# x, the weights and w_down laid out by the host in runs per partition, and the first tables ahead of the second tile of x

**Profile.** How to read it: one execution, slowest core, us unless ns; L and a number is a source line. 1 busy time by engine, 2 the same in 40 slices (tenths; PEclk the granted TensorE clock), 3 DMA queues, 4 the chain that set the end, 5 groups by cost and what they waited for, 6 DMA issues and landing times.

```text
span 1725.3 us, 33555 instructions; the slowest of 8 cores (1708.4 to 1725.3 us)
## 1 busy us (share of the span) xinstructions
PE 1609.0 (93%) x10873; PEld 795.6 (46%) x11056; DVE 1096.8 (64%) x1665; ACT 805.1 (47%) x1063; POOL 664.3 (39%) x971
## 2 busy tenths in 40 slices
PE   3899998989999967999999999999999999999996
PEld 1445454555545534444444444444444444444443
DVE  0344445665666767794794794794794794794773
ACT  0355556665666845551541541542542542542450
POOL 1000000000000225375475575575565565565534
PEclk9899999999999788999999999999999999999999
DMA  9567867877685442971531531541541541531421
GB/s 143 104 139 130 165 136 174 185 153 176 161 190 126 157 147 57 261 212 46 208 125 59 197 133 50 199 144 50 196 147 50 196 135 62 195 100 64 155 74 49
DMA packets 100107, 235.08 MB, mean 136 GB/s; under 512 B 22368, under 2 KB 70624, under 8 KB 84448
## 3 DMA queue, kind: packets, MB, share of 16 engines
q1 hardware_dynamic: 72448, 199.37, 34.9%
q0 software_dynamic: 27488, 33.56, 14.5%
HBM read 228.70 MB, written 49.28 MB: 161 GB/s over the span
## 4 chain that ended last, share of the span: by engine, by line
PE 77%; DMA 8%; issue 6%; DVE 4%; POOL 3%; ACT 2%; SPq 1%; DVEq 0%; ACTq 0%; POOLq 0%
PE pall L641 29%; PE pall L662 16%; PE pall L510 6%; PE pall L608 6%; PE pall L542 5%; PE pall L557 5%; PE pall L577 4%; DMA sb_tabA<-etab 3%; PE pall L537 3%; DMA sb_wo<-w_o 2%; POOL sb_xr L967 1%; DMA sb_xb<-x_d 1%; DVE sb_pt L871 1%; DMA sb_wu<-wup_d 1%; PE pall L532 1%
## 5 line engine op out<-in xcount | busy, mean ns | idle before, releaser
L641 PE MATMUL pall<-sb_hT,sb_wu 128*128 128x512 bf16 x2746 | 618.3, 380 | 8.5 <-DMA sb_wu<-wup_d 3.1
L641 PEld LDWEIGHTS pall<-sb_hT,sb_wu 128*128 128x128 bf16 x2816 | 274.7, 98 | 333.0 <-issue 7.2
L778 ACT ACTIVATE sb_ys<-pall,sb_cst 128x512 f32<-128x512 f32 x352 | 254.2, 773 | 305.5 <-PE pall L641 283.9
L718 ACT ACTIVATE sb_pt<-pall 128x1024 bf16<-128x1024 f32 (+1 forms) x236 | 238.4, 1016 | 189.6 <-PE pall L577 187.6
L662 PE MATMUL pall<-sb_wd,sb_gT 128*128 128x512 bf16 x1383 | 303.9, 379 | 1.4
L1033 POOL TENSOR_TENSOR sb_gT<-sb_ys 128x512 bf16<-128x512 f32 x176 | 191.9, 1091 | 128.6 <-ACT sb_ys L758 128.6
L662 PEld LDWEIGHTS pall<-sb_wd,sb_gT 128*128 128x128 bf16 x1408 | 136.6, 98 | 163.9 <-issue 2.8
L916 DVE SCALAR_TENSOR_TENSOR sb_ys<-pall,sb_cst,sb_ys 128x512 f32<-128x512 f32 x176 | 131.3, 746 | 79.4 <-ACT sb_ys L778 78.5
L758 ACT ACTIVATE sb_ys<-sb_ys 128x512 f32<-128x512 f32 x176 | 110.6, 629 | 128.5 <-POOL sb_ys L1045 126.7
L967 POOL TENSOR_TENSOR sb_xr<-sb_xr,sb_gb 128x1024 f32<-128x1024 f32 x64 | 151.3, 2363 | 43.5 <-DVE sb_xr L818 43.0
L608 PE MATMUL pall<-sb_pt,sb_ones 128*64 128x128 bf16 (+1 forms) x1488 | 163.4, 277 | 0.0
(11 more groups left out here) (75 smaller groups left out, 1524.0 us busy)
## 6 DMA issues: line engine op xcount, KB each, us to landing
sb_wu<-wup_d SPq DMA_DIRECT2D x88, 1024.0 KB, 5.0
sb_xb<-x_d SPq DMA_DIRECT2D x24, 1024.0 KB, 7.8
sb_xr<-x SPq DMA_DIRECT2D x32, 512.0 KB, 6.0
y<-sb_xr SPq DMA_DIRECT2D x31, 512.0 KB, 2.7
wup_d<-w_up POOLq DMA_DIRECT2D x11, 1024.0 KB, 22.2
sb_xb<-xT POOLq DMA_DIRECT2D x8, 1024.0 KB, 16.1
x_d<-sb_xb SPq DMA_DIRECT2D x8, 1024.0 KB, 5.5
accT_d<-sb_oT SPq DMA_DIRECT2D x64, 128.0 KB, 5.8
```

The costliest lines, as they stand in the source:

```text
L641: mm = pe.matmul(pall[:, pair_banks(u)[half], :], lhsT=wu[k % NWU][:, kc, off + half * 128:off + half * 128 + 128], rhs=hT[t % 2][:, kc, : ...
L718: act.activation(out=pt[i % NPT][:, :, lo:512], in_=pall[:, SLOT_BANK[("S", i)]:SLOT_BANK[("S", i)] + 2, lo:512], func=AF.Exp, scale=0.125 ...
L778: act.activation(out=ys[n % NY][:, half, 0:TT], in_=pall[:, pair_banks(PAIRS_T * t + i)[half], :], func=AF.Identity, scale=col(C_CW + cc * ...
```

**Timings so far.**

| what | us |
|---|---|
| time, median of 3 runs (1720.59 to 1725.7) | 1720.64 |
| profiled execution, span of its slowest core (core 6) | 1725.3 |
| PE busy | 1609.0 (93%) |
| DVE busy | 1096.8 (64%) |
| ACT busy | 805.1 (47%) |
| POOL busy | 664.3 (39%) |
| q0, the software queue (GpSimd's), packets / MB | 27488 / 33.56, 14.5% of 16 engines |

**Task.**

```python
proj = h @ w_in                                  # 1024 x 2304
oa = rms_norm(mixer_a(qa, ka, va, sinks), g_a)   # 8 heads, window of 128 keys, ALiBi, sinks
ob = rms_norm(mixer_b(qb, kb, vb), g_b)          # 8 heads, patterns (128,1),(512,4),(2048,16), merged
h = layer_norm(ALPHA * h + concat(oa, ob) @ w_o, ln1)
u = causal_dwconv(h @ w_up, conv_w, conv_b)      # 1024 x 5632, 3 taps
ff = (gelu(u[..., :2816]) * u[..., 2816:]) @ w_down
h = layer_norm(ALPHA * h + ff, ln2)
```

**Patch.** The host now stores x as [tile, partition, chunk, position], w_in as four parts, each with all 8 chunks of a partition one behind the other, w_up as [partition, group, chunk, column], and w_down as [partition, chunk, column]. A load of a tile then reads one run per partition: 16 KB for x and for the 512 columns of values, 24 KB and 8 KB for the next two parts of w_in, 16 KB for a group of w_up, 44 KB for half of w_down; before, the runs were 2 KB, 2 KB, 3 KB, 1 KB, 2 KB and 4 KB. w_in's first 1536 columns, one tile in SBUF before, are three tiles now, so that the written side is one run as well. The load of tabA is issued ahead of x tile 1. The matmuls and their order are the same.

```diff
--- before.py
+++ after.py
@@ -228,11 +228,11 @@
 
 def build_nc():
     nc = bass.Bass("TRN2", target_bir_lowering=False)
-    xT = nc.dram_tensor("xT", [D, S], F32, kind="ExternalInput").ap()
-    w_in = nc.dram_tensor("w_in", [D, 2304], F32, kind="ExternalInput").ap()
+    xT = nc.dram_tensor("xT", [NTT, 128, 8, TT], F32, kind="ExternalInput").ap()
+    w_in = nc.dram_tensor("w_in", [128, 8 * 2304], F32, kind="ExternalInput").ap()
     w_o = nc.dram_tensor("w_o", [D, D], F32, kind="ExternalInput").ap()
-    w_up = nc.dram_tensor("w_up", [D, 2 * DFF], F32, kind="ExternalInput").ap()
-    w_down = nc.dram_tensor("w_down", [DFF, D], F32, kind="ExternalInput").ap()
+    w_up = nc.dram_tensor("w_up", [128, NJ // 2, 8, 512], F32, kind="ExternalInput").ap()
+    w_down = nc.dram_tensor("w_down", [128, NJ, D], F32, kind="ExternalInput").ap()
     cst_d = nc.dram_tensor("cst", [128, NCST], F32, kind="ExternalInput").ap()
     etab_d = nc.dram_tensor("etab", [128, 16, 768], F32, kind="ExternalInput").ap()
     x = nc.dram_tensor("x", [S, D], F32, kind="ExternalInput").ap()
@@ -243,13 +243,9 @@
     x_d = nc.dram_tensor("x_d", [NTT, 128, 8, TT], BF16, kind="Internal").ap()
     wup_d = nc.dram_tensor("wup_d", [128, NJ // 2, 8, 512], BF16, kind="Internal").ap()
 
-    xT_v = xT.rearrange("(kc p) t -> p kc t", p=128)
     x_v = x.rearrange("(n p) c -> p n c", p=128)
     y_v = y.rearrange("(n p) c -> p n c", p=128)
-    w_in_v = w_in.rearrange("(kc p) c -> p kc c", p=128)
     w_o_v = w_o.rearrange("(kc p) c -> p kc c", p=128)
-    w_up_v = w_up.rearrange("(kc p) (g c) -> p g kc c", p=128, c=512)
-    w_down_v = w_down.rearrange("(j p) c -> p j c", p=128)
     v_out = v_d.rearrange("j (b p) c -> b p j c", p=128)
     v_r1 = v_d.rearrange("j (b p) c -> j p b c", p=128)
     v_r4 = v_d.rearrange("j (n p r) c -> j p n r c", p=128, r=4)
@@ -286,7 +282,9 @@
             with ExitStack() as st:
                 vB23 = [sb(st, f"vB{i}", [128, VROW], BF16) for i in range(2, 4)]
                 acc32 = sb(st, "acc32", [128, 2, S], F32)
-            w_in_bf = sb(ab, "w_in_bf", [128, 8, 1536], BF16)
+            w_val = sb(ab, "w_val", [128, 8, 512], BF16)
+            w_mid = sb(ab, "w_mid", [128, 8, 768], BF16)
+            w_end = sb(ab, "w_end", [128, 8, 256], BF16)
             qA = sb(ab, "qA", [128, 2, 4, TT], BF16)
             kA = sb(ab, "kA", [128, S], BF16)
             vA = sb(ab, "vA", [128, VROW], BF16)
@@ -530,16 +528,16 @@
                         for b in range(4):
                             for kc in range(8):
                                 mm = pe.matmul(out[:, b * 128:(b + 1) * 128], lhsT=xt[:, kc, b * 128:(b + 1) * 128],
-                                               rhs=w_in_bf[:, kc, 1152:1280], start=b == 0 and kc == 0,
+                                               rhs=w_mid[:, kc, 640:768], start=b == 0 and kc == 0,
                                                stop=b == 3 and kc == 7)
                     elif c < 4:
                         for kc in range(8):
                             mm = pe.matmul(out, lhsT=xt[:, kc, c * 128:(c + 1) * 128],
-                                           rhs=w_in_bf[:, kc, 0:512], start=kc == 0, stop=kc == 7)
+                                           rhs=w_val[:, kc, :], start=kc == 0, stop=kc == 7)
                     else:
-                        w0 = 128 * c if c < 6 else 128 * (c - 1) if c < 10 else 128 * c
+                        part, w0 = (w_end, 128 * (c - 10)) if c >= 10 else (w_mid, 128 * (c - 4 - (c > 6)))
                         for kc in range(8):
-                            mm = pe.matmul(out, lhsT=w_in_bf[:, kc, w0:w0 + 128], rhs=xt[:, kc, :],
+                            mm = pe.matmul(out, lhsT=part[:, kc, w0:w0 + 128], rhs=xt[:, kc, :],
                                            start=kc == 0, stop=kc == 7)
                     mm.then_inc(proj_mm, 1)
                 elif kind in ("rms", "wo", "tr"):
@@ -972,10 +970,14 @@
                 if t >= 2:
                     pool.wait_ge(proj_mm, NPT0 * (t - 1))
                     pool.wait_ge(x_out[t % 2], 16 * (t // 2))
-                pool.dma_start(out=xb[t % 2][:], in_=xT_v[:, :, t * TT:(t + 1) * TT]).then_inc(xb_in[t % 2], 16)
-
-            def load_w(k, lo, hi):
-                pool.dma_start(out=w_in_bf[:, :, lo:hi], in_=w_in_v[:, :, lo:hi]).then_inc(win_in[k], 16)
+                pool.dma_start(out=xb[t % 2][:], in_=xT[t]).then_inc(xb_in[t % 2], 16)
+
+            def w_in_part(lo, hi):
+
+                return w_in[:, 8 * lo:8 * hi].rearrange("p (kc c) -> p kc c", kc=8)
+
+            def load_w(k, dst, lo, hi):
+                pool.dma_start(out=dst[:], in_=w_in_part(lo, hi)).then_inc(win_in[k], 16)
 
             def load_tab(p):
                 if p >= 6:
@@ -983,21 +985,21 @@
                 pool.dma_start(out=tabB[p % 2][:], in_=etab_d[:, 3 * p - 8:3 * p - 5, :]).then_inc(tabB_in[p % 2], 16)
 
             def cast_up(k):
-                pool.dma_start(out=wup_d[:, k, :, :], in_=w_up_v[:, k, :, :]).then_inc(wup_cast, 16)
+                pool.dma_start(out=wup_d[:, k, :, :], in_=w_up[:, k, :, :]).then_inc(wup_cast, 16)
 
             load_x(0)
-            load_w(0, 0, 512)
-            load_w(1, 512, 1280)
-            load_w(2, 1280, 1536)
+            load_w(0, w_val, 0, 512)
+            load_w(1, w_mid, 512, 1280)
+            load_w(2, w_end, 1280, 1536)
+            pool.dma_start(out=tabA[:], in_=etab_d[:, 0:4, :]).then_inc(tabA_in, 16)
             load_x(1)
-            pool.dma_start(out=tabA[:], in_=etab_d[:, 0:4, :]).then_inc(tabA_in, 16)
             for t in range(2, NTT):
                 load_x(t)
                 if t == 3:
                     load_tab(4)
                     load_tab(5)
                 elif t == 5:
-                    pool.dma_start(out=wq_bf[:], in_=w_in_v[:, :, 1536:2304]).then_inc(wq_in, 16)
+                    pool.dma_start(out=wq_bf[:], in_=w_in_part(1536, 2304)).then_inc(wq_in, 16)
                 elif t >= 6:
                     cast_up(t - 6)
             for p in range(4, 7):
@@ -1021,7 +1023,7 @@
                 pool.memset(yt[:, :, TT:TT + 2], 0.0).then_inc(ys_zero, 1)
             attention_over(pool)
             for part in range(2):
-                pool.dma_start(out=wd[:, 11 * part:11 * part + 11, :], in_=w_down_v[:, 11 * part:11 * part + 11, :]).then_inc(wd_in, 16)
+                pool.dma_start(out=wd[:, 11 * part:11 * part + 11, :], in_=w_down[:, 11 * part:11 * part + 11, :]).then_inc(wd_in, 16)
 
             def gate(n):
                 t, j = n // NJ, n % NJ
@@ -1231,12 +1233,15 @@
     pa = _perm_a()
     cols = np.concatenate([np.arange(1792, 2304), np.arange(512, 640), pa, np.arange(640, 768)] +
                           [np.arange(b + 128 * p, b + 128 * p + 128) for p in range(4) for b in (768, 1280)])
-    w_in_p = np.ascontiguousarray(w_in[:, cols])
+    w_in_p = w_in[:, cols].reshape(8, 128, 2304).transpose(1, 0, 2)
+    w_in_p = np.ascontiguousarray(np.concatenate([w_in_p[:, :, lo:hi].reshape(128, -1) for lo, hi in
+                                                  ((0, 512), (512, 1280), (1280, 1536), (1536, 2304))], axis=1))
     rows = np.concatenate([pa, np.arange(512, 1024)]).reshape(-1)
     w_o_p = np.ascontiguousarray(w_o[rows, :])
     ucols = np.concatenate([np.concatenate([np.arange(j * 128, (j + 1) * 128),
                                             np.arange(DFF + j * 128, DFF + (j + 1) * 128)]) for j in range(NJ)])
-    w_up_p = np.ascontiguousarray(w_up[:, ucols])
+    w_up_p = np.ascontiguousarray(w_up[:, ucols].reshape(8, 128, NJ // 2, 512).transpose(1, 2, 0, 3))
+    w_down_p = np.ascontiguousarray(w_down.reshape(NJ, 128, D).transpose(1, 0, 2))
     cst = np.zeros((128, NCST), np.float32)
     g_att = np.concatenate([np.asarray(norm_a_g, np.float32), np.asarray(norm_b_g, np.float32)])[rows]
     cst[:, C_GATT:C_GATT + 8] = g_att.reshape(8, 128).T
@@ -1251,8 +1256,8 @@
     nc = build_nc()
     in_maps = []
     for b in range(8):
-        in_maps.append({"x": np.ascontiguousarray(x[b]), "gb": gb, "xT": np.ascontiguousarray(x[b].T), "w_in": w_in_p, "w_o": w_o_p, "w_up": w_up_p,
-                        "w_down": w_down, "cst": cst, "etab": etab})
+        in_maps.append({"x": np.ascontiguousarray(x[b]), "gb": gb, "xT": np.ascontiguousarray(x[b].reshape(NTT, TT, 8, 128).transpose(0, 3, 2, 1)), "w_in": w_in_p, "w_o": w_o_p, "w_up": w_up_p,
+                        "w_down": w_down_p, "cst": cst, "etab": etab})
     res = run_bass_kernel_spmd(nc, in_maps, core_ids=list(range(8)))
     out = np.stack([np.asarray(res.results[b]["y"]) for b in range(8)], axis=0)
     return out.astype(np.float32)
```

**Predicted.** The prediction took the kernel's start to be bound by the software queue's converting loads, not TensorE. Savings of 6.6 + 2 + 7.3 + 2 = 18 us gave 1702 us, range 1694 to 1711, with 0.93 on faster by over 0.3%.

**After the run.** Slower: a run takes 0.92% more time than it did.

The change made the kernel slower: the ratio of times, new to old, is 1.0092 with a 95% interval of 1.0074 to 1.0109, some 16 us on 1722. In three of the new kernel's seven executions, and in some of the runs further down, one die had a lower granted clock and a longer span; they are left out of all ratios, which is why the plain median of the new kernel, 1745.16 us against 1722.2, lies higher. In the profiled executions the slowest cores have spans of 1734.9 us (core 2) and 1725.3 us (core 6), 9.6 us apart; the medians of the dies went from 1713.2 and 1715.2 to 1724.6 and 1725.4 us, about 11.

A forecast was written before the change was run, and what follows sets the result against it.

The forecast's parts named there:

- TensorE's first matmul comes near 20.3 us, 6.6 us saved: Kernel start: x and the first weights (2.1 MB) load in 12.3 us in place of 18.2, saving 6.6 us.
- 10.6 had been taken: First loads: assumed rate of some 10.6 GB/s an engine with larger runs, against 7.2 before.
- The wait for the query and key weights goes, 2 us: First projection: the query and key weights, which cost 2.3 us more, no longer hold TensorE up; 2 us saved.
- the 9.2 expected: First projection: the 1.57 MB behind the first weights take 9.2 us, about what four value projections take.
- The tables of decay and mask, now ahead of the second x, come in time, 7.25 us saved: First attention unit: tables land near 37 us, are needed at about 41, so the 7.25 us wait goes.
- 2 us of low clock go: Behind the tables' wait: 16 matmuls take 5.74 us against about 3.6 at full speed; some 2 us saved.
- Sum of the start, 18 us: Kernel start: 6.6 + 2 + 7.3 + 2 = 18 us saved, nearly all of it reaching the end.
- Later loads (x, w_up, w_down) get shorter, but there TensorE is busy nearly throughout; I add nothing: After the start: shorter loads of x, w_up and w_down were given no saving.
- The way to a slower kernel: Attention stage: long software-queue packets delay stores, reloads and weight stream, costing more than the start gains; about 1728 us; slower 0.02.

**Why the prediction was wrong.**

Predicted were 1702 us, 1694 to 1711; the measured ratio of 1.0092 makes it about 1738 us.

The main cause, outright: the load of w_down, which has over 100 us to spare, became a load of long packets (22.5 KB instead of 2 KB written). Where it ran beside the up projection's weight stream, the DMA engines took nearly as many packets of one as of the other, 62 against 65 in ten microseconds. So the stream, with its packets of 8 KB, fell to 53 GB/s, where TensorE uses up 1 MB in 7 us. TensorE's wait for it rose from 3.1 to 27.6 us.

With w_down alone put back into rows and all else as changed, the kernel took 1709.81 us, 0.84% less than before (interval 0.66% to 1.02%); with w_down alone changed it took 1755.53 us, 1.8% more (1.58% to 1.98%). With the new layout and only a gap of 64 bytes behind each 4 KB, so that a packet is 2 KB again, one execution took 1708.66 us; with runs of 16 KB, packets of 8 KB, the wait was 15.4 us and the ratio to the kernel before 1.0035 (1.0005 to 1.0066). So the length of w_down's packets did it.

Point by point:

- **TensorE's first matmul comes near 20.3 us, 6.6 us saved, as larger packets of x and the first weights go faster: held.** It started at 20.30 us instead of 26.9. Large packets carried 10.0 GB/s an engine in the first stretch against 7.2 before; 10.6 had been taken, between two rates read from rows. One of the two, that of the tables' load, was misread as 11.5: 0.17 MB in 23.2% of 16 engines over 3.6 us is 12.7 GB/s an engine.
- **The wait for the query and key weights goes, 2 us: missed.** It was 3.2 us after, 2.3 before. TensorE finished the four value projections sooner (from 20.3 on, 8.6 us) than the 1.57 MB came in, 11.6 us after the first weights instead of the 9.2 expected.
- **The tables of decay and mask, now ahead of the second x, come in time, 7.25 us saved: nearly.** A wait of 1.8 us was left, so 5.5 us were saved. The load was expected to land near 37 us and landed at 42.1; VectorE began with it at 42.3.
- **2 us of low clock go, on the 16 matmuls behind the wait for the tables: held, but there was more.** These took 3.63 us instead of 5.74, so 2.1 were saved. The sum had nothing for two groups ahead of them: the 16 for key and first query took 3.61 us instead of 5.17, the 32 for the values 8.59 instead of 9.27, 2.2 us together. The granted clock was 1.00 over the first tile after, 0.90 before.
- **Sum of the start, 18 us: near, in part by luck.** It was 15.9 us at the second tile and 18.7 at the up projection, between two different cores. The savings on the two later waits fell short by 4.7 us together, and the 2.2 us of faster matmuls that the sum did not have made up for about half of that. With w_down in rows the kernel is 14 us faster than before in the timed runs; no run parts the tables' move from the new layouts of x, w_in and w_up.
- **"Later loads (x, w_up, w_down) get shorter, but there TensorE is busy nearly throughout; I add nothing": this step failed.** A faster load of w_down was put at nothing because TensorE was busy beside it. TensorE was busy there because the weight stream just kept up: while w_down was in flight before, from 681 to about 758 us, the DMA engines were busy nearly throughout (from 700 to 740 us the packets of w_down's queue took 52.8% of 16 engines' time and those of the stream's 49.7%), a load of the stream took up to 14.0 us instead of 5.0, and TensorE already waited 3.1 us once. So that stretch had little reserve, and it was read as one with plenty. Giving w_down the larger share made it land 28.7 us sooner (46.7 instead of 75.4), for nothing, and took that share from the stream: the first tile of the up projection took 28.2 us more.
- **The way to a slower kernel was seen, at another place.** The prediction named long packets of the software queue that hold up stores, reloads "and the weight stream", but put the waits into the attention stage, gave 1728 us, and gave slower a chance of 2%. The mechanism was right, the stage and the weight were not: from the second tile of x to the up projection, the attention stage among it, the kernel took 607 us after and 610 before, so nothing was lost there. It should have been followed to the largest long load, w_down, and to what runs beside it.

The timed loss is some 16 us and that of the two profiles 9.6. The profiled execution of the kernel before was the slowest of its seven (1725.7 us, median 1722.2) and that of the kernel after the fastest of the four compared (1736.4, median 1738.05), which accounts for about 5 of the 6 us. The slowest core among eight sets the time: in both profiles one core of each pair of neighbours (0 and 1, 2 and 3, and so on) is longer than the other, by 9 to 16 us. In the kernel after, the four long ones (1730.6 to 1734.9 us) waited 27.6 to 30.7 us for the stream, the four short ones (1717.6 to 1718.7) 21.0 to 23.2. Why one core of a pair is longer, in the kernel before too, stays open.

**What to carry to other kernels.**

When a load is made faster, ask what it shares the DMA engines with, not only who waits for it: where packets were taken in turn here, the longer ones won the bytes, so long runs belong to the transfer that is waited for and short ones to the one that has time. Issuing the patient load later may do as well; no run tried it. A background load beside a stream that just keeps up can reach the critical path through the length of its packets. Lay out by the host what opens the kernel, as here x, w_in and the tables' place in the queue, and judge each load's layout by itself, since one of four can turn the sum.

**What the runs showed of the hardware.**

Where w_down's load and the weight stream both had work for the same engines, they got nearly equal numbers of packets, from 2 to 22.5 KB: 62 and 65 in 10 us with 22.5 KB against 8 KB, 143 and 141 with 8 KB against 8 KB, 308 and 279 with 2 KB against mostly 8 KB. Their bytes follow from that: 1.40 against 0.53 MB, 1.17 against 1.02, 0.63 against 2.06. TensorE's wait for the stream went 27.6, 15.4, and 0 to 3 us. Counts were not equal with the smallest packets: from 44 to 51 us of the kernel before, the hardware queue had 774 packets of some 250 bytes against 432 of 2 KB in the software queue.

The Trainium skill states the turns in "DMA: Bandwidth & Descriptors", section "Queues, rings and completion order": an engine goes round the queues that have work and drains a whole packet of one, typically some 9 to 17 descriptors (single orders to move bytes), before it turns to the next. The three pairs of nearly equal counts above agree with the turns; no run here shows how many descriptors a packet of the profile holds.

More bytes in flight in long packets did not mean more in total: in those ten microseconds the engines wrote 195 GB/s with packets of 22.5 KB, 220 with 8 KB and 270 with 2 KB. w_down's bytes are read in float32, twice what is written, so with the reads the three are about 335 GB/s (195 + 140), 337 (220 + 117) and 333 (270 + 63). The side that is read was thus nearly the same in all three, and what changed is who got it. It is no ceiling: from 703 to 713 us of the kernel after, as w_down's load ended, it came to some 400 GB/s (321 + 79).
